# First tap of the mixer's convolution moved from ScalarE (PSUM) to GpSimd (SBUF), with new instruction orders

## What was changed

GpSimd makes the tap `xc = xa4*w[3] + b` from the copy in SBUF. `act_xa` keeps only the copy, and the PSUM bank is free after it. The wait of `xc`'s writer for the previous reader (`v_ii`) moves to GpSimd; VectorE's first tap waits for GpSimd's semaphore `l_tp`. The lists of all five engines and the order of the ring are new throughout; the core is shown, with the parts of the lists that belong to the start.

```diff
+    def pool_tp(k, ct):
+        q, N = 4 * k + ct, width_of(k)
+        pool.wait_ge(a_xa, q + 1)
+        if k > 0:
+            pool.wait_ge(v_ii, 2 * (k - 1) + ct // 2 + 1)
+        else:
+            pool.wait_ge(m_cst, 16)
+        if k == 0:
+            tap = xa4[:, ct, 0:134].rearrange("p (a b) -> p a b", a=2)[:, :, 3:67]
+            ov = xc[:, ct, 0:N].rearrange("p (a b) -> p a b", a=2)
+        else:
+            tap = xa4[:, ct, 3:3 + N]
+            ov = xc[:, ct, 0:N]
+        pool.tensor_scalar(out=ov, in0=tap, scalar1=C("wca", 1, ct * 4 + 3), scalar2=C("bca", 1, ct), op0=ALU.mult,
+                           op1=ALU.add).then_inc(l_tp, 1)
...
     def act_xa(k, ct):
...
             act.activation(out=xa4[:, ct, 3:3 + N], in_=src, func=AF.Copy).then_inc(a_xa, 1)
-        if k > 0:
-            act.wait_ge(v_ii, 2 * (k - 1) + ct // 2 + 1)
-        act.activation(out=xc[:, ct, 0:N], in_=src, func=AF.Identity, scale=C("wca", 1, ct * 4 + 3),
-                       bias=C("bca", 1, ct)).then_inc(a_tp, 1)
...
     def dve_conv(k, pr):
...
-                    dve.wait_ge(a_tp, q + 1)
+                    dve.wait_ge(l_tp, q + 1)
...
     def pe_ring(kind, k, i):
...
             elif was == "x":
-                pe.wait_ge(a_tp, q0 + 1)
+                pe.wait_ge(a_xa, q0 + 1)
...
     def sp_a():
+        sp_load(2)
+        sp_gpre()
         sp_load(1)
         sp_load(0)
         sp_cst()
-        sp_gpre()
         sp_load(4)
-        sp_load(2)
         sp_load(3)
         sp_gvb()
+        sp_load(7)
+        sp_load(5)
+        sp_vns()
         sp_load(6)
-        sp_load(5)
         sp_gains()
-        sp_vns()
         sp_load(8)
...
     def pool_a():
+        pool_ident()
         pool_ws()
-        pool_ident()
+        pool_win(1)
         pool_win(0)
-        pool_win(1)
         pool_wri()
+        pool_tp(0, 0)
         pool_win(2)
         pool_win(3)
+        pool_tp(0, 1)
         pool_wo(0)
         pool_vs()
+        pool_tp(0, 2)
+        pool_tp(0, 3)
+        pool_tp(1, 0)
+        pool_tp(1, 1)
         pool_wo(1)
+        pool_tp(1, 2)
+        pool_tp(1, 3)
         pool_acc(0, 0)
+        pool_tp(2, 0)
+        pool_tp(2, 1)
         pool_acc(1, 0)
         pool_acc(1, 1)
+        pool_tp(2, 2)
+        pool_acc(1, 2)
+        pool_tp(2, 3)
         pool_acc(1, 3)
-        pool_acc(1, 2)
...
```

More of the change, by code:

```diff
@@ L317, in sp_a @@
         sp_cst()
-        sp_gpre()
         sp_load(4)
-        sp_load(2)
         sp_load(3)
         sp_gvb()
+        sp_load(7)
+        sp_load(5)
+        sp_vns()
         sp_load(6)
-        sp_load(5)
         sp_gains()
-        sp_vns()
         sp_load(8)
-        sp_load(7)
+        sp_load(10)
         sp_load(9)
-        sp_load(10)
+        sp_store(0)
+        sp_h2(0)
+        sp_load(12)
+        sp_store(1)
         sp_load(11)
-        sp_store(1)
-        sp_store(0)
+        sp_store(3)
+        sp_store(2)
         sp_store(4)
         sp_load(13)
-        sp_load(12)
-        sp_store(2)
-        sp_store(3)
         sp_load(14)
         sp_load(16)
-        sp_h2(0)
+        sp_store(6)
+        sp_store(7)
+        sp_store(5)
         sp_load(15)
-        sp_store(5)
-        sp_store(7)
-        sp_store(6)
         sp_store(8)
+        sp_store(10)
+        sp_store(9)
+        sp_h2(9)
         sp_store(11)
-        sp_store(9)
-        sp_store(10)
-        sp_h2(9)
         sp_store(12)
         sp_h2(10)
-        sp_store(13)
         sp_h2(11)
         sp_h2(12)
+        sp_store(15)
+        sp_store(13)
         sp_store(14)
-        sp_store(15)
         sp_h2(13)
@@ L532, in pool_a @@
         pool_acc(3, 0)
+        pool_tp(4, 0)
+        pool_tp(4, 1)
+        pool_acc(3, 1)
+        pool_tp(4, 2)
         pool_wup_first()
-        pool_acc(3, 1)
+        pool_tp(4, 3)
         pool_acc(3, 2)
         pool_acc(3, 3)
+        pool_acc(4, 0)
         pool_unit(0, 0, 0)
         pool_unit(0, 0, 1)
-        pool_acc(4, 0)
         pool_unit(0, 0, 2)
-        pool_acc(4, 1)
         pool_unit(0, 1, 0)
         pool_unit(0, 1, 1)
+        pool_acc(4, 1)
+        pool_acc(4, 2)
         pool_unit(0, 1, 2)
-        pool_acc(4, 2)
         pool_unit(0, 2, 0)
@@ L716, in pe_a @@
         pe_c2()
-        pe_v(0, 0)
         pe_xa(0, 0)
         pe_xa(0, 1)
+        pe_v(0, 0)
+        pe_xa(0, 2)
         pe_ri(0, 0)
-        pe_ri(0, 1)
-        pe_norm(1, 2)
         pe_s(0, 0)
         pe_s(0, 1)
-        pe_xa(0, 2)
+        pe_norm(1, 2)
+        pe_ri(0, 1)
+        pe_xa(0, 3)
+        pe_s(0, 2)
         pe_u(0, 0)
-        pe_s(0, 2)
+        pe_norm(1, 3)
         pe_u(0, 1)
-        pe_u(0, 2)
[L730 to L734, removed]
+        pe_s(0, 3)
+        pe_g(0, 0)
+        pe_norm(1, 4)
+        pe_g(0, 1)
+        pe_g(0, 2)
+        pe_u(0, 2)
+        pe_u(0, 3)
         pe_xa(1, 0)
-        pe_s(0, 3)
-        pe_g(0, 2)
         pe_xa(1, 1)
-        pe_u(0, 3)
+        pe_ri(0, 2)
         pe_g(0, 3)
-        pe_ri(0, 2)
+        pe_xa(1, 2)
         pe_ri(0, 3)
-        pe_xa(1, 2)
         pe_v(1, 0)
@@ L749, in pe_a @@
         pe_xa(1, 3)
-        pe_ss(0, 0)
         pe_s(1, 0)
+        pe_norm(1, 5)
         pe_ri(1, 0)
         pe_ri(1, 1)
-        pe_norm(1, 5)
+        pe_ss(0, 0)
+        pe_u(1, 0)
         pe_s(1, 1)
+        pe_u(1, 1)
+        pe_u(1, 2)
+        pe_s(1, 2)
+        pe_s(1, 3)
         pe_wo(0, 0)
[L757 to L760, removed]
         pe_g(1, 0)
-        pe_u(1, 2)
         pe_g(1, 1)
@@ L765, in pe_a @@
         pe_ri(1, 2)
+        pe_g(1, 3)
+        pe_ri(1, 3)
         pe_u(1, 3)
-        pe_ri(1, 3)
+        pe_v(2, 0)
         pe_norm(2, 0)
-        pe_g(1, 3)
+        pe_norm(1, 6)
         pe_ss(1, 1)
-        pe_norm(1, 6)
-        pe_v(2, 0)
+        pe_v(2, 1)
+        pe_norm(1, 7)
         pe_ss(1, 0)
-        pe_v(2, 1)
+        pe_v(2, 2)
         pe_wo(1, 0)
-        pe_norm(1, 7)
         pe_norm(1, 8)
-        pe_v(2, 2)
-        pe_wo(1, 1)
         pe_v(2, 3)
         pe_xa(2, 0)
+        pe_wo(1, 1)
+        pe_s(2, 0)
         pe_xa(2, 1)
-        pe_norm(1, 9)
[L784 to L793, removed]
+        pe_xa(2, 2)
+        pe_wo(1, 2)
+        pe_g(2, 0)
+        pe_xa(2, 3)
+        pe_ri(2, 0)
+        pe_g(2, 1)
+        pe_ri(2, 1)
+        pe_s(2, 1)
+        pe_u(2, 0)
+        pe_norm(1, 9)
         pe_s(2, 2)
-        pe_s(2, 3)
+        pe_wo(1, 3)
+        pe_g(2, 2)
+        pe_g(2, 3)
+        pe_norm(2, 1)
         pe_u(2, 1)
         pe_u(2, 2)
-        pe_wo(1, 3)
-        pe_g(2, 2)
         pe_ri(2, 2)
-        pe_g(2, 3)
+        pe_s(2, 3)
         pe_ri(2, 3)
         pe_u(2, 3)
-        pe_norm(2, 1)
         pe_norm(1, 10)
@@ L830, in pe_a @@
         pe_ri(3, 1)
+        pe_norm(2, 5)
         pe_g(3, 2)
-        pe_norm(2, 5)
         pe_s(3, 1)
         pe_s(3, 2)
-        pe_wo(2, 3)
-        pe_norm(1, 14)
-        pe_g(3, 3)
+        pe_u(3, 0)
         pe_u(3, 1)
         pe_s(3, 3)
+        pe_wo(2, 3)
+        pe_g(3, 3)
         pe_ri(3, 2)
+        pe_norm(1, 14)
+        pe_u(3, 2)
+        pe_u(3, 3)
         pe_ri(3, 3)
         pe_norm(2, 6)
-        pe_u(3, 2)
-        pe_u(3, 3)
         pe_v(4, 0)
+        pe_ss(3, 1)
         pe_norm(1, 15)
-        pe_ss(3, 1)
+        pe_norm(2, 7)
         pe_v(4, 1)
         pe_ss(3, 0)
+        pe_norm(2, 8)
         pe_v(4, 2)
         pe_wo(3, 0)
-        pe_norm(2, 7)
-        pe_norm(2, 8)
-        pe_wo(3, 1)
         pe_norm(1, 16)
@@ L857, in pe_a @@
         pe_xa(4, 0)
-        pe_wo(3, 2)
+        pe_wo(3, 1)
         pe_xa(4, 1)
         pe_g(4, 0)
+        pe_wo(3, 2)
         pe_xa(4, 2)
+        pe_g(4, 1)
         pe_xa(4, 3)
-        pe_g(4, 1)
+        pe_ri(4, 0)
         pe_s(4, 0)
-        pe_ri(4, 0)
         pe_ri(4, 1)
+        pe_s(4, 1)
         pe_u(4, 0)
+        pe_s(4, 2)
+        pe_wo(3, 3)
         pe_u(4, 1)
-        pe_s(4, 1)
-        pe_wo(3, 3)
-        pe_s(4, 2)
+        pe_g(4, 2)
+        pe_g(4, 3)
         pe_s(4, 3)
-        pe_g(4, 2)
         pe_u(4, 2)
-        pe_g(4, 3)
         pe_ri(4, 2)
+        pe_ri(4, 3)
+        pe_norm(2, 9)
         pe_u(4, 3)
-        pe_ri(4, 3)
+        pe_norm(2, 10)
         pe_unit(0, 0, 0)
-        pe_norm(2, 9)
-        pe_norm(2, 10)
+        pe_ss(4, 1)
         pe_unit(0, 0, 1)
-        pe_ss(4, 1)
+        pe_ss(4, 0)
         pe_unit(0, 0, 2)
-        pe_ss(4, 0)
+        pe_wo(4, 0)
         pe_unit(0, 1, 0)
-        pe_wo(4, 0)
+        pe_norm(2, 11)
+        pe_wo(4, 1)
         pe_unit(0, 1, 1)
-        pe_wo(4, 1)
-        pe_norm(2, 11)
         pe_unit(0, 1, 2)
@@ L1144, in act_a @@
         act_sq1(1, 0)
-        act_lam()
         act_r1(0, 0)
         act_r1(1, 0)
-        act_rv(0, 0)
         act_xa(0, 0)
         act_xa(0, 1)
+        act_lam()
         act_sq1(1, 1)
+        act_xa(0, 2)
+        act_r1(1, 1)
+        act_rv(0, 0)
+        act_sq1(1, 2)
```

(290 more changed lines are left out.)

141 lines of the change are left out of this document (57 added, 84 removed), and 34 rows, old and new, of the table RING_SEQ.

## The computation

```python
hn = rmsnorm(x, g_pre1)
z = hn @ w_in                      # gate_a | xa | u | v
xa_c, new_conv = causal_dwconv(xa, conv_prev, w_conv_a, b_conv_a)   # width 4: y = b + sum_j xa[t-3+j]*w[j]
h, h_last = rg_lru(xa_c, h0, ...)  # r, i gates by matmul of xa_c; then a linear recurrence
ya = rmsnorm(h * gelu(gate_a), g_out_a)
vn = layernorm(v, g_v, b_v)
yb = rmsnorm(spatial_gate(u, vn, w_s, b_s), g_out_b)
x = x + rmsnorm(concat([ya, yb]) @ w_o, g_post1)
hn2 = rmsnorm(x, g_pre2)
upc, new_ffn = causal_dwconv(hn2 @ w_up, ...)                       # width 3
x = x + rmsnorm((gelu(upc[:, :DFF]) * upc[:, DFF:]) @ w_down, g_post2)
```

## The kernel as it stood

| what | value |
|---|---|
| times of 3 runs | 908.48, 908.95, 1009.34 us |
| profiled execution | 906.31 us |
| span of the slowest core, core 0 | 905.2 us (all cores 897.3 to 905.2) |
| busy: TensorE, VectorE, ScalarE, GpSimd | 790.6, 576.4, 533.4, 216.7 us |
| chain that ended last, by engine | TensorE 69%, ScalarE 9%, DMA 8%, issue 6%, VectorE 6%, GpSimd 1% |
| granted TensorE clock, core 0 | 0.969 |

### One profiled run, no edit

How to read it: one execution, slowest core, us unless ns; L and a number is a source line. 1 busy time by engine, 2 the same in 40 slices (tenths; PEclk the granted TensorE clock), 3 DMA queues, 4 the chain that set the end, 5 groups by cost and what they waited for, 6 DMA issues and landing times.

```text
span 905.2 us, 15847 instructions; the slowest of 8 cores (897.3 to 905.2 us)
## 1 busy us (share of the span) xinstructions
PE 790.6 (87%) x4876; PEld 454.7 (50%) x4918; DVE 576.4 (64%) x1011; ACT 533.4 (59%) x972; POOL 216.7 (24%) x288
## 2 busy tenths in 40 slices
PE   2478589579669778889999999999999999999995
PEld 1344244234234444556666644457777777754442
DVE  3477669768877877678888811128788778841111
ACT  1578859858858989756776721136666666632111
POOL 4100000000010013335555410104444444420100
PEclk9998899799999999989999999999999999999998
DMA  9981140453318227658888573333443443303333
GB/s 166 211 197 48 45 125 16 91 142 106 94 31 179 59 36 167 136 114 127 131 132 133 94 190 55 50 56 59 71 66 54 69 71 59 61 8 47 49 58 58
DMA packets 33331, 82.84 MB, mean 92 GB/s; under 512 B 13856, under 2 KB 14304, under 8 KB 32352
## 3 DMA queue, kind: packets, MB, share of 16 engines
q0 software_dynamic: 16656, 55.91, 38.5%
q1 hardware_dynamic: 16592, 25.91, 8.8%
HBM read 99.27 MB, written 20.62 MB: 132 GB/s over the span
## 4 chain that ended last, share of the span: by engine, by line
PE 69%; ACT 9%; DMA 8%; issue 6%; DVE 6%; POOL 1%; ACTq 0%; DVEq 0%; SPq 0%; POOLq 0%
PE ps L957 34%; PE ps L991 19%; PE ps L690 5%; PE ps L610 5%; DMA sb_r<-w_in 4%; PE ps L961 2%; DMA vns<-sb_arena 2%; DMA h<-sb_hn2T 2%; DVE sb_arena L1650 1%; PE ps L952 1%; ACT sb_arena L1066 1%; ACT sb_arena L1072 1%; DVE sb_arena L1944 1%; PE ps L621 1%; ACT sb_xio L1119 1%
## 5 line engine op out<-in xcount | busy, mean ns | idle before, releaser
L957 PE MATMUL ps<-sb_hn2T,sb_xio 128*128 128x343 bf16 (+1 forms) x2304 | 357.2, 312 | 7.9 <-DVE sb_arena L1944 5.9
L1944 DVE SCALAR_TENSOR_TENSOR sb_arena<-ps,sb_cst,sb_arena 128x341 f32<-128x341 f32 (+2 forms) x576 | 305.5, 590 | 61.0 <-ACT sb_arena L1400 60.6
L957 PEld LDWEIGHTS ps<-sb_hn2T,sb_xio 128*128 128x128 bf16 x2304 | 223.5, 99 | 119.9 <-issue 10.2
L1400 ACT ACTIVATE sb_arena<-ps,sb_cst 128x341 f32<-128x341 f32 (+2 forms) x288 | 187.1, 654 | 117.9 <-PE ps L957 46.3
L488 POOL TENSOR_TENSOR sb_arena<-sb_arena 128x342 bf16<-128x342 f32 x144 | 131.5, 914 | 234.7 <-ACT sb_arena L1381 179.6
L991 PE MATMUL ps<-sb_r,sb_arena 128*128 128x512 bf16 x799 | 175.2, 379 | 0.9
L991 PEld LDWEIGHTS ps<-sb_r,sb_arena 128*128 128x128 bf16 x816 | 79.8, 98 | 95.9
L1970 DVE SCALAR_TENSOR_TENSOR sb_bc<-ps,sb_smf,sb_bc 128x1024 f32<-128x1024 f32 x17 | 21.8, 1284 | 155.4 <-ACT sb_smf L1427 155.4
L610 PE MATMUL ps<-sb_arena,sb_r 128*128 128x512 bf16 (+1 forms) x469 | 97.1, 361 | 9.8 <-DMA sb_r<-w_in 3.6
L1422 ACT ACTIVATE sb_xio<-ps 128x1024 bf16<-128x1024 f32 x17 | 17.4, 1024 | 142.8 <-PE ps L991 142.8
L690 PE MATMUL ps<-sb_r,sb_arena 128*128 128x512 bf16 x265 | 65.6, 401 | 15.2 <-DVE sb_xio L1658 7.6
(11 more groups left out here) (125 smaller groups left out, 664.1 us busy)
## 6 DMA issues: line engine op xcount, KB each, us to landing
sb_xio<-w_up POOLq DMA_DIRECT2D x48, 512.0 KB, 6.1
sb_xio<-x SPq DMA_DIRECT2D x17, 512.0 KB, 6.5
sb_xio<-x POOLq DMA_DIRECT2D x17, 512.0 KB, 5.6
y<-sb_xio SPq DMA_DIRECT2D x17, 512.0 KB, 3.5
y<-sb_bc POOLq DMA_DIRECT2D x17, 512.0 KB, 5.4
sb_r<-w_down POOLq DMA_DIRECT2D x12, 512.0 KB, 7.0
sb_r<-w_in POOLq DMA_DIRECT2D x4, 1024.0 KB, 22.8
h<-sb_hn2T SPq DMA_DIRECT2D x9, 256.0 KB, 3.8
```

Source lines behind the costliest of these rows:

```text
L957: m = pe.matmul(bk[:, 0:n + 2], lhsT=wup[j % 3][:, kt, hb * 128:(hb + 1) * 128], rhs=hn2T[:, kt, t0:t0 + n + 2], start=(kt == 0), stop=(kt ...
L1400: act.activation(out=acc[:, 0:nq], in_=B[BANK[u] + i][:, 0:nq], func=AF.Identity, scale=C("wcf", 1, cc * 3), bias=C("bcf", 1, cc)).then_in ...
L1944: dve.scalar_tensor_tensor(out=acc[:, 0:nq], in0=bk[:, tap:tap + nq], scalar=C("wcf", 1, cc * 3 + tap), in1=acc[:, 0:nq], op0=ALU.mult, op ...
```

## A guess before measuring

The prediction took stage A, the first 430 us, to be bound by the chain of blocks handed between engines, none full. About 3 us from ScalarE's relief and 4 us from the start made 7 us less: 902 us, range 889 to 914.

## Timing with the edit

Change in run time: -1.0%.

The new kernel takes 900.02 us (median of 5 runs) against 908.95 us before; the ratio is 0.9897, with a 95% interval of 0.987 to 0.9924. That is 1.0% faster, some 9 us.

A forecast was written before the change was run, and what follows sets the result against it.

The forecast's parts named there:

- The sum: Stage A, the first 430 us: ScalarE's relief, about 3 us, and the rearranged start, 4 us; 7 us less, 902 us.
- About 3 us come back directly: Stage A: of 12.5 us of taps removed from ScalarE, a fifth lies on the path, so about 3 us are won.
- I give this 4 us: Start of the kernel: the store of vns, in the chain from 46.9 to 66.4 us, leaves earlier; 4 us won.
- One tap at about 1.2 us on GpSimd, little lost or won by VectorE's wait: Stage A convolution: taps cost mostly idle GpSimd 20 us in all; VectorE idled only 3.9 us for that tap before.
- The slower side, 923 us, by a GpSimd list that delays the taps: Stage A: residual loads stop GpSimd's in-order list; each pair comes 1.8 us later, 14 us over eight full pairs.

The follow-up runs named there:

- the old end: The new kernel with the old order of the last 90 us of the mixer stage (from about 300 us), against the kernel before: ratio 1.004 (1.0026 to 1.0054).

## Review

### Why the prediction was right in size and wrong in its cause

The main cause of the gain is the order of work in the last 90 us of the mixer stage (called the new end here), where the last block's output projections and norms are woven into the first units of the up-projection. That order alone, on the kernel before, with the tap still on ScalarE, gives a ratio of 0.9939, 5.5 us of some 9; the new kernel with the old order there takes 1.004 of the time before. Between 300 and 400 us TensorE's idle time falls from 20.9 to 16.0 us on one core, its granted clock rises from 0.93 to 0.98, and it runs 548 matmuls in place of 494. Counted from the start of the program that is 45 more by 400 us (1,721 against 1,676). 32 matmuls of that stretch's units take 4.83 us, 0.151 us each, so 45 of that size would be some 7 us by estimate; the down-projections of that core begin 6.5 us sooner (509.5 in place of 516.0 us).

- **The time.** 902 us were forecast in a range of 889 to 914 us, faster by less than 2%. Measured: 900.02 us. The sum came out near, but by luck: the move of the tap by itself gave nothing, the start gave no lead, and most of the gain came from an order that it did not weigh.
- **"About 3 us come back directly" from ScalarE's relief.** This step failed. It spread the part of the whole chain that ScalarE holds (9%, 81 us) over the 430 us of the stage, and let a fifth of the 12.5 us come back; but a share of a chain does not say that the removed operations stand on it. ScalarE did get 14.6 us lighter in the first 300 us, and at 300 us the kernel was no further: the time went into ScalarE's own waits. With the tap moved alone the ratio is 1.0003, and with the tap and the new end 0.9955, not below the 0.9939 of the new end alone. Only within the new order of the first 300 us does the tap's place count: with all new orders, the weight loads held back as there, and the tap on ScalarE the ratio is 0.996, against 0.9897 on another occasion. The Trainium skill (Perfetto Trace Analysis, Optimization Strategies) says that where the matmul engine idles, the engines to work on are those that block its path; the trace agrees: TensorE waited 1.3 us in all for ScalarE's tap up to 400 us on the slowest core of before, while its waits for the norm and for the bank that VectorE reads at the end of the stage (3.8 and 2.8 us on core 5) are among those that the new order shortened.
- **"I give this 4 us" for the start.** This failed too. The early store of `vns`, one of the outputs, did leave the chain, but ScalarE had waited only 0.4 us for it, and TensorE's idle time in the first 40 us is the same within 0.2 us on the slowest core of before (12.6 us busy before, 12.5 after), and at 300 us there is no lead over the kernel before.
- **One tap at about 1.2 us on GpSimd, little lost or won by VectorE's wait.** Too dear: 864 ns in the mean, 13.8 us for the sixteen large ones, not 20. VectorE's idle time for the large taps rose from 3.9 to 9.6 us, with no cost in time that the run with the tap moved alone could show.
- **The slower side, 923 us, by a GpSimd list that delays the taps.** It lay outside the stated range, and it did not come; with the tap moved alone VectorE waited 9.3 us for it in all, and the time stayed.
- **What was left out.** The prediction weighed the orders of the start and passed over those of the stage's end. There the chain of before, on its slowest core, holds two stores of `h`, 7.9 us from 343 us and 8.9 us from 376 us; in the new kernel's slowest core one is left, 7.1 us. VectorE waits for such a store before it copies the next transposed rows. With the old end the last norm that TensorE needs stood behind a copy that waited 4.5 us on core 5; with the new end alone that copy waits for no store, and the norm comes 4.8 us earlier.

Which of the new end's parts counts most (units between output projections, later transposes, the order of SyncE's stores and the wait for them) was not tried one by one and stays open; the traces show VectorE's wait for the stores of `h` from 300 to 400 us falling from 4.7 us or more to 4.1 us or less on every core, one cause among those, shown by its rows and not by a run of its own. How the new first 300 us and the tap together gain the last 0.4% is shown only in part: among four kernels with the same end, the new one starts the first unit of the up-projection at 303.6 us in the mean over its cores, against 306.2 to 309.1 us in the kernels with the old first 300 us or with the tap on ScalarE. With the old end it is the other way round: there that unit starts at 304.8 us with the new first 300 us and at 301.4 us in the kernel before. So the two parts have to fit each other; which steps make them fit stays open.

### What to carry to other kernels

When a change brings a moved operation and new orders together, count the work done by TensorE at a few fixed times in both traces before crediting the operation: here the two were level at 300 us of 390. Where the lists differ around that time, compare a step that stands at the same place in both. Time taken off operations that TensorE does not wait for can become idle time of their engine, as here with the tap moved alone; look for the stretch where TensorE itself waits, and in an in-order list look for a step that waits for a store ahead of one that TensorE needs. An operation in an in-order list also times what stands behind it: take it out, and loads may leave early and hold up one that is needed sooner.

### What the runs showed of the hardware

**A GpSimd operation and a VectorE operation that reads two operands from SBUF stretch beside each other.** In the new kernel, over the eight cores, the 16 taps of 512 columns that ran beside the convolution's steps of VectorE (line 1584, both inputs in SBUF) for more than 0.65 us took 1.27 to 1.45 us; the other 112 took 0.76 to 1.08 us. Eight taps of 1.08 us had no VectorE operation beside them, so this is not the only cause of a long one. The VectorE steps beside a tap, 24 with more than 0.3 us in common, took 0.77 to 1.24 us, the others 0.75 us in the median. In the run with the tap moved alone VectorE's steps mostly kept their pace: of two taps there, 3.63 us together, the first took 2.45 us beside steps of about 0.7 us each, and the second 1.19 us, mostly beside two other operations of VectorE:

```profile
283.15 3.63 POOL L446 TENSOR_SCALAR sb_arena<-sb_arena,sb_cst 128x512 f32<-128x512 f32 x2 [0.79 <-ACT sb_arena L1082]
```

```profile
281.71 3.41 DVE L1584 SCALAR_TENSOR_TENSOR sb_arena<-sb_arena,sb_cst 128x512 f32<-128x512 f32 x5 [0.81 <-POOL sb_arena L446]
```

In the new kernel two taps, the first of them beside VectorE's line 1691, which reads PSUM, took 1.52 us together:

```profile
210.32 1.52 POOL L446 TENSOR_SCALAR sb_arena<-sb_arena,sb_cst 128x512 f32<-128x512 f32 x2 [6.42 <-ACT sb_arena L1082]
```

```profile
209.80 1.28 DVE L1691 SCALAR_TENSOR_TENSOR sb_xio<-ps,sb_sm,sb_bc 128x1024 f32<-128x1024 f32 x1
```

The Trainium skill (SBUF — State Buffer, SBUF: two separate sides) says that GpSimd and VectorE share one pair of ports under an exclusive lock, which VectorE takes for operations with two inputs in SBUF; the trace agrees in that the taps over 1.2 us, in the new kernel and with the tap moved alone, all ran beside such steps; the lock itself shows in no row here. The Trainium skill (GPSIMD Engine Reference, Elementwise — side-by-side cycle accounting) gives 768 ns for 512 elements in its best case; the trace agrees, with a median of 765 ns.

**The load of one tile of x took 20.6 us** where the parts of w_in and w_o had been issued ahead of it, though they were needed later; with those held back for 17 us the stall of 12.6 us behind it was gone.
